# A first norm that starts from the scale alone, with its shift added as a bias, 16 conditioning blocks moved to the first mixer, and loads ordered by what releases them

## The chip, the cores and the metric

The kernel runs on one core of one Trainium2 chip, alone on it. The metric is device time in microseconds of one execution; the median of three runs is compared. Five engines work in parallel: TensorE (PE, matmuls; PEld is its weight load), VectorE (DVE), ScalarE (ACT), GpSimd (POOL) and SyncE (SP), which here issues nearly all transfers. Each engine runs its own instructions in the order in which they are written and waits on semaphores for the others.

## The reference

The input is one sequence of 256 tokens with width 1024, and a condition vector c. Twelve stages follow one another; each is x = x + gate * f(norm(x)). Eight are gated feed-forward layers (ffn) with 2752 or 2816 hidden units, and four are mixers: windowed attention beside a short gated convolution (ab), dense attention with rotary positions beside a long convolution (cd), dilated and top-k attention (hy), and sliding-window attention (sw). In the first six stages the norm is conditioned:

```
m = (silu(c) @ w_mod + b_mod).reshape(3, 3, D)        # one such m for each of the two layers
adaln_in(x, g, m, i) = rmsnorm(x, g) * (1 + m[i, 1]) + m[i, 0]
x = x + 0.5 * m[0, 2] * swiglu(adaln_in(x, norm_g[0], m, 0), w1, w3, w2)
swiglu(h, w1, w3, w2) = (silu(h @ w1) * (h @ w3)) @ w2
```

So each of the 18 groups of m (a shift, a scale or a gate of 1024 numbers) is a product of the condition with a 1024 x 1024 matrix of 4.2 MB. The last six stages have norms without a condition.

## The kernel before

**Layout and weights.** Everything is held transposed, 128 features on the partitions and 256 tokens along the row, in KD = 8 pieces. The weights come as one stream of 192 triples t of three blocks (128 x 1024 f32, 0.5 MB). In an ffn, step j of 22 uses triple FIRST[i] + j: blocks 0 and 1 are 128 columns of w1 and w3, block 2 is 128 rows of w2. Blocks 0 and 1 (the pair) land in `land`, block 2 in `land_d`, two slots each. Every product is made from bf16 halves: ScalarE writes the high half of a block into `ring_hi` (L1237), VectorE subtracts and writes the low half into `ring_lo` (L1714, "split" below), and `product` makes three matmuls, high x high, low x high, high x low (L478 to L480). The order of the splits is one list written out by hand, SPLITS, made of BEGIN, then for each stage ENTRY, STEPS or OWN, and LEAVE; ScalarE and VectorE both follow it.

**An ffn step.** TensorE makes 48 matmuls into one of three banks `pw` (`up`), ScalarE takes SiLU, VectorE multiplies (gu, L1793), ScalarE writes the high half `a_hi`, VectorE the low half `a_lo` (L1795), and two steps later TensorE adds the step's product with block 2 into `acc` (`down`, 24 matmuls).

**The conditioning blocks.** Group g, block k of w_mod is loaded into one of MODR = 4 slots of `modw`; VectorE multiplies it with the condition and sums along the row in one instruction (`mod_block`, L1603). A slot is loaded again when its last block has been used (`mod_used`). Groups 0 and 1, the shift and the scale of the first norm, are computed before anything else; 48 blocks (groups 2 to 7) are spread over 20 steps of stage 0, and the others over stages 2, 3 and 5.

**The first norm.** VectorE waits for group 1, splits pair 0, then writes h = x * scale * root (L1693) for piece after piece; ScalarE adds the shift and writes `h_hi` (L1211), VectorE the low half `h_lo` (L1698). TensorE's first step waits for them. In stages 2, 3 and 5 (RAW) the first two steps already run on an input without shift, and the shift's product with the weights is made by matmuls of one column into `pssq` (`shift_products`) and joins as the bias of SiLU and gate.

**SP's queue.** One loop over the triples issues the conditioning blocks of that step, the third block of triple t + 1 and the pair of triple t + 3. Each waits for the split that frees its slot, and all behind it in the queue wait too:

```
                    for g, k in mods[n] if n < len(mods) else []:
                        load_mod(g, k)
                    if t == 0:
                        load_pair(2)
                    load_down(t + 1)
                    load_pair(t + 3)
```

**The first mixer (ab, stage 1)** projects 18 chunks into two banks, which ScalarE evacuates (L1327) between the splits of later triples; VectorE squares the query and key pieces for the head norms (L1818), splits, waits for the roots, scales them (L1823) and goes on through the pairs of heads. In the sliding-window mixer (sw, stage 10) ScalarE splits three triples before its first exponentials; the normalised rows are transposed by TensorE (L740).

## Time and profile before

| | |
|---|---|
| median of 3 runs | 1894.96 us (1894.03 to 1899.43) |
| the profiled execution | 1900.21 us |
| its span, first to last instruction | 1898.4 us |
| mean granted TensorE clock | 0.989 of 2.4 GHz |
| transfers over the span | 423.01 MB, mean 223 GB/s |

A profile row of the timeline gives the start and the duration in microseconds from the start of the span, the engine, the line of the kernel, the operation, the tile that it writes, and in brackets how long its engine had stood idle and what ended that. Rows with xN merge N instructions. Rows of windows give a stretch, its length, the busy time and count of PE, PEld, DVE, ACT and POOL, then the granted clock, the DMA engines' busy share and GB/s.

### The profile page before, as it was taken

Reading aid. Unit: us, or ns where it says so; the run is one execution under the profiler, and the core shown is the slowest. Engines: PE = TensorE matmul, PEld = TensorE weight load, DVE = VectorE, ACT = ScalarE, POOL = GpSimd, SP = SyncE. Lnnn points to the kernel's source line nnn. Section 1 sums busy time; section 2 is a strip of 40 time slices with the busy share of each in tenths; the row PEclk is TensorE's granted clock in tenths of the full one; section 3 lists DMA queues with packets and bytes.
Section 4 is the critical chain, followed back from the end, with each engine's and each line's share of the span. In section 5 each row is a group of like instructions: output and inputs, shape, how many; then the busy total and the mean of one; then the engine's idle time right before and its main releaser. Section 6 shows DMA issues by size and latency. Waiting matters only on the chain.

```text
span 1898.4 us, 39377 instructions
## 1 busy us (share of the span) xinstructions
PE 1828.6 (96%) x16704; PEld 1598.1 (84%) x16704; DVE 1402.7 (74%) x2247; ACT 987.8 (52%) x1633; POOL 6.6 (0%) x15
## 2 busy tenths in 40 slices
PE   3999999999999999999999999999999999899998
PEld 2888687888888887788888888888888888778887
DVE  6899757898889977686677667867667766658664
ACT  3544556544655455364455446566446444556443
POOL 0000000000000000000000000000000000000000
PEclk7999999999999999999999999999999999999999
DMA  8999544898589943467756664266665666415661
GB/s 321 385 377 372 209 162 152 308 331 302 188 324 375 374 147 123 156 208 240 240 190 217 203 202 170 101 224 212 200 201 186 215 202 203 158 67 200 211 205 52
DMA packets 84810, 423.01 MB, mean 223 GB/s; under 512 B 9347, under 2 KB 9523, under 8 KB 57339
## 3 DMA queue, kind: packets, MB, share of 16 engines
q1 hardware_dynamic: 82700, 412.56, 61.5%
q0 software_dynamic: 1936, 7.95, 1.2%
q8 instruction: 132, 2.16, 0.5%
q14 instruction: 42, 0.34, 0.1%
HBM read 419.34 MB, written 1.13 MB: 221 GB/s over the span
## 4 chain that ended last, share of the span: by engine, by line
PE 74%; DVE 4%; ACT 2%; DMA 1%; issue 1%; SPq 0%; DVEq 0%; ACTq 0%
PE pw L478 15%; PE pw L480 15%; PE pw L479 15%; PE acc L478 8%; PE acc L480 8%; PE acc L479 8%; PE acc L740 1%; DVE ring_lo L1714 1%; DMA land_d<-stream 1%; PE acc L759 1%; DVE gu L1861 0%; PE pw L910 0%; PE pssq L549 0%; PE pw L720 0%; ACT prob L1280 0%
## 5 line engine op out<-in xcount | busy, mean ns | idle before, releaser
L478 PE MATMUL pw<-h_hi,ring_hi 128*128 128x256 bf16 x3128 | 854.9, 273 | 26.5 <-DVE h_lo L1698 18.7
L480 PE MATMUL pw<-h_hi,ring_lo 128*128 128x256 bf16 x3128 | 854.7, 273 | 0.0
L479 PE MATMUL pw<-h_lo,ring_hi 128*128 128x256 bf16 x3128 | 854.6, 273 | 0.0
L1714 DVE TENSOR_TENSOR ring_lo<-land,ring_hi 128x1024 bf16<-128x1024 f32 x422 | 498.3, 1219 | 40.6 <-ACT ring_hi L1237 40.1
L1237 ACT ACTIVATE ring_hi<-land 128x1024 bf16<-128x1024 f32 x422 | 422.1, 1044 | 94.6 <-DMA land<-stream 60.7
L478 PE MATMUL acc<-a_hi,ring_hi 128*128 128x256 bf16 x1408 | 384.5, 273 | 3.5 <-DVE a_lo L1795 3.5
L480 PE MATMUL acc<-a_hi,ring_lo 128*128 128x256 bf16 x1408 | 384.6, 273 | 0.0
L479 PE MATMUL acc<-a_lo,ring_hi 128*128 128x256 bf16 x1408 | 384.6, 273 | 0.0
L478 PEld LDWEIGHTS pw<-h_hi,ring_hi 128*128 128x128 bf16 x3128 | 306.5, 98 | 78.1 <-DVE h_lo L1698 20.8
L479 PEld LDWEIGHTS pw<-h_lo,ring_hi 128*128 128x128 bf16 x3128 | 306.7, 98 | 36.3 <-issue 0.3
L480 PEld LDWEIGHTS pw<-h_hi,ring_lo 128*128 128x128 bf16 x3128 | 306.8, 98 | 36.1
L1714 DVE TENSOR_TENSOR ring_lo<-land_d,ring_hi 128x1024 bf16<-128x1024 f32 x209 | 255.6, 1223 | 67.5 <-ACT ring_hi L1237 67.4
L1237 ACT ACTIVATE ring_hi<-land_d 128x1024 bf16<-128x1024 f32 x209 | 218.2, 1044 | 43.3 <-DMA land_d<-stream 43.2
L1251 ACT ACTIVATE gu<-gu 128x256 f32<-128x256 f32 x88 | 36.7, 417 | 286.7 <-DVE gu L1786 286.7
L1603 DVE SCALAR_TENSOR_TENSOR modw<-modw,condb 128x1024 f32<-128x1024 f32 x144 | 171.2, 1220 | 15.4 <-DMA modw<-wmod 14.9
L1256 ACT ACTIVATE a_hi<-gu 128x256 bf16<-128x256 f32 x176 | 73.3, 416 | 174.4 <-DVE gu L1793 170.9
L478 PEld LDWEIGHTS acc<-a_hi,ring_hi 128*128 128x128 bf16 x1408 | 138.1, 98 | 19.9 <-DVE a_lo L1795 3.8
L479 PEld LDWEIGHTS acc<-a_lo,ring_hi 128*128 128x128 bf16 x1408 | 138.1, 98 | 16.2
L480 PEld LDWEIGHTS acc<-a_hi,ring_lo 128*128 128x128 bf16 x1408 | 138.0, 98 | 16.1
L1795 DVE TENSOR_TENSOR a_lo<-gu,a_hi 128x256 bf16<-128x256 f32 x170 | 72.4, 426 | 82.0 <-ACT a_hi L1256 82.0
L1786 DVE TENSOR_TENSOR gu<-pw,rs 128x512 f32<-128x512 f32 x88 | 60.7, 690 | 90.9 <-PE pw L480 90.9
L1254 ACT ACTIVATE gu<-pw 128x256 f32<-128x256 f32 x82 | 30.7, 374 | 112.4 <-PE pw L480 112.4
(296 smaller groups left out, 1679.7 us busy)
## 6 DMA issues: line engine op xcount, KB each, us to landing
land<-stream SPq DMA_DIRECT2D x211, 1024.0 KB, 5.7
land_d<-stream SPq DMA_DIRECT2D x209, 512.0 KB, 4.3
modw<-wmod SPq DMA_DIRECT2D x144, 512.0 KB, 7.3
biasT<-bias_rows POOLq DMA_DIRECT2D x3, 1536.0 KB, 10.9
biasT<-bias_rows POOLq DMA_DIRECT2D x1, 3072.0 KB, 18.6
cst_s<-cst SPq DMA_DIRECT2D x1, 1792.0 KB, 12.0
x<-xT SPq DMA_DIRECT2D x1, 1024.0 KB, 9.9
out<-proj SPq DMA_DIRECT2D x4, 256.0 KB, 2.1
```

What stands on the lines that cost most here:

```text
L478: mm(o, lhs[0], rhs[0], start=start, stop=False, skip_group_check=True)
L479: mm(o, lhs[0], rhs[1], start=False, stop=False, skip_group_check=True)
L480: return mm(o, lhs[1], rhs[0], start=False, stop=stop, skip_group_check=True)
L740: m = mm(acc[:, o:o + P], (pb_cd if kind == "cd" else pb)[g % 2][:, a, tt, kt * P:(kt + 1) * P], turner[:, a, tt, :], start=(kt == tt == 0 ...
L1237: fn(ring_hi[:, t % RING, b, :], land[:, t % LAND, b, :] if b < 2 else land_d[:, DOWN_NO[t] % LAND, :], ACT.Copy).then_inc(hi_ready, 1)
L1251: fn(sig[:, j % 2, :], sig[:, j % 2, :], ACT.Silu).then_inc(silu_done, 1)
L1254: fn(sig[:, j % 2, :], pw[j % (LAG + 1)][:, 0:S], ACT.Silu).then_inc(silu_done, 1)
L1256: fn(a_hi[:, j % (LAG + 1), :], act_in[:, j % 2, :], ACT.Copy).then_inc(a_hi_ready, 1)
L1603: v.scalar_tensor_tensor(modw[:, k % MODR, :], modw[:, k % MODR, :], 1.0, condb[:], ALU.mult, ALU.mult, accum_out=macc[:, g % 2, k:k + 1]) ...
L1714: v.tensor_tensor(ring_lo[:, t % RING, b, :], land[:, t % LAND, b, :] if b < 2 else land_d[:, DOWN_NO[t] % LAND, :], ring_hi[:, t % RING, ...
L1786: v.tensor_tensor(gu[:, j % 2], pw[j % (LAG + 1)][:].rearrange("p (b s) -> p b s", b=2), rs[:].unsqueeze(1).to_broadcast([P, 2, S]), ALU.m ...
L1795: v.tensor_tensor(a_lo[:, j % (LAG + 1), :], act_in[:, j % 2, :], a_hi[:, j % (LAG + 1), :], ALU.subtract).then_inc(act_ready, 1)
```

## The change

Group 0 is now the scale and group 1 the shift (the host swaps them). The first norm waits for group 0 alone; its three first steps (UNSHIFTED = 3) run on h without shift (`up_plain`), and the shift's products with their weights (`shift0_products`) become the bias of SiLU and gate (`gated_plain`). From step 3 on the hidden state with shift is used (`hidden_plain`). Pair 0 is loaded and split first, and the order of the first splits is new. The eight shift blocks stand between the splits of pairs 1 and 2. Groups 6 and 7 (16 blocks) move from stage 0 to three places of the first mixer (`mods_ab`), in slots of which two lie in the unused end of `biasT`. SP's order is no longer a fixed pattern: `load_groups` sorts all loads by the split after which their slot is free. Two loads of constants move to later steps of stage 0.

```
-MOD0 = 2
+MOD0 = 1
+UNSHIFTED = 3
+AB_MODS = ((2, 2, 6), (3, 2, 6), (8, 1, 4))
...
-        entry.append([(f + 2, 0), (f + 2, 1)] if kind == "ffn" else [(f + 1, 2)])
+        entry.append([] if i == 0 else [(f + 2, 0), (f + 2, 1)] if kind == "ffn" else [(f + 1, 2)])
...
+            if i == 0:
+                steps[0, 0] = steps[0, 0][1:] + steps[0, 0][:1]
...
-BEGIN = [(0, 0), (0, 1), (1, 0), (1, 1), (0, 2)]
+BEGIN = [(0, 0), (0, 1), (1, 0), (1, 1), (2, 0), (2, 1), (0, 2)]
...
-MOD_AT = {0: [[]] + spread(2, 8, 20) + [[]], 2: [[]] * 3 + spread(8, 12, 17) + [[]] * 2,
+MOD_AT = {0: [[]] * 3 + spread(2, 6, 18) + [[]], 2: [[]] * 3 + spread(8, 12, 17) + [[]] * 2,
...
+SHIFT0 = {1: [(1, k) for k in range(4)], 2: [(1, k) for k in range(4, KD)]}
+_ab = iter([(g, k) for g in (6, 7) for k in range(KD)])
+MOD_AB = {(back, b): [next(_ab) for _ in range(count)] for back, b, count in AB_MODS}
+
+
+def load_groups():
+
+    freed = [(SPLIT_NO[t - LAND, 1], 0, "pair", t) for t in range(LAND + 1, NT)]
+    freed += [(SPLIT_NO[DOWN_TRIPLES[n - LAND], 2] if n >= LAND else 0, 0, "down", t) for t, n in DOWN_NO.items() if n]
+    ahead = {(g, k): 0 for g in range(MOD0) for k in range(KD)}
+    for t in SHIFT0:
+        for g, k in SHIFT0[t]:
+            ahead[g, k] = SPLIT_NO[t, 1]
+    for (back, b), some in MOD_AB.items():
+        for g, k in some:
+            ahead[g, k] = SPLIT_NO[FIRST[1] + back, b]
+    for i in MOD_AT:
+        if i == 2:
+            for g, k in ((g, k) for some in MOD_AB.values() for g, k in some):
+                freed.append((max(SPLIT_NO[STEPS[0, NFF - 1][-1]], ahead[g - (k < MODR), (k - MODR) % KD]), 1, "mod", (g, k)))
+        for j, some in enumerate(MOD_AT[i]):
+            for g, k in some:
+                ahead[g, k] = SPLIT_NO[STEPS[i, j][0]] - 1
+                early = SPLIT_NO[STEPS[i, max(j - 3, 0)][-1]]
+                freed.append((max(early, ahead[g - (k < MODR), (k - MODR) % KD]), 1, "mod", (g, k)))
+    freed.sort(key=lambda load: load[0:2])
+    groups, at = {}, 0
+    for i, (_, blocks) in enumerate(STAGES):
+        for n in range(-(-blocks // 3)):
+            end = at
+            while end < len(freed) and freed[end][0] <= SPLIT_NO.get((FIRST[i] + n + 1, 1), len(SPLITS)):
+                end += 1
+            groups[i, n] = [load[2:] for load in freed[at:end]]
+            at = end
+    assert at == len(freed)
+    return groups
+
+
+LOADS = load_groups()
...
+        def mod_slot(g, k):
+
+            if g in (6, 7) and k % MODR < 2:
+                return biasT[:].rearrange("p h c -> p (h c)")[:, 4096 + k % MODR * D:4096 + (k % MODR + 1) * D]
+            return modw[:, k % MODR, :]
...
-            for k in range(4):
+            load_pair(0)
+            for k in range(2):
                 load_mod(0, k)
             sp.dma_start(x[:], xT).then_inc(x_in, 16)
             sp.dma_start(par_s[:, 0:PAR_FIRST], par[:, 0:PAR_FIRST]).then_inc(par_in, 16)
-            for k in range(4, KD):
+            for k in range(2, KD):
                 load_mod(0, k)
+            load_pair(1)
             for k in range(4):
                 load_mod(1, k)
-            load_pair(0)
+            load_pair(2)
             for k in range(4, KD):
                 load_mod(1, k)
-            load_pair(1)
             load_down(0)
-            sp.dma_start(par_s[:, PAR_FIRST:PAR_W], par[:, PAR_FIRST:PAR_W]).then_inc(rest_in, 16)
-            sp.dma_start(oh_s[0:33, :], cst0[0:33, 0:HOT]).then_inc(cst0_in, 16)
             for i, (kind, blocks) in enumerate(STAGES):
...
-                    for g, k in mods[n] if n < len(mods) else []:
-                        load_mod(g, k)
-                    if t == 0:
-                        load_pair(2)
-                    load_down(t + 1)
-                    load_pair(t + 3)
-                    if i == 0 and n == 1:
+                    for what, which in LOADS[i, n]:
+                        if what == "mod":
+                            load_mod(*which)
+                        elif what == "pair":
+                            load_pair(which)
+                        else:
+                            load_down(which)
...
+                def up_plain(j):
+
+                    for b in range(2):
+                        await_triple(t0 + j, b + 1)
+                        for k in range(KD):
+                            if j == b == 0:
+                                pe.wait_ge(plain_ready, k + 1)
+                            m = product(pw[j][:, b * S:(b + 1) * S], weights(t0 + j, b, k, slice(0, P)), [raw_hi[:, k, :], raw_lo[:, k, :]],
+                                        start=(b == 0 and k == 0), stop=(k == KD - 1))
+                    m.then_inc(gu_ready, 1)
+
+                def shift0_products(j):
+
+                    pe.wait_ge(shift0_ready, 1)
+                    if j:
+                        pe.wait_ge(bias0_out, 1)
+                    for b in range(2):
+                        await_triple(t0 + j, b + 1)
+                        for k in range(KD):
+                            o = S + 2 * j + b
+                            m = product(pssq[:, o:o + 1], weights(t0 + j, b, k, slice(0, P)), [shift0[:, 0, k:k + 1], shift0[:, 1, k:k + 1]],
+                                        start=(j < 2 and b == 0 and k == 0), stop=(k == KD - 1))
+                    return m
...
+                    if i == 0 and j < UNSHIFTED:
+                        up_plain(j)
+                        if j == UNSHIFTED - 1:
+                            shift0_products(0).then_inc(bias0_mm, 1)
+                            for later in range(1, UNSHIFTED):
+                                m = shift0_products(later)
+                            m.then_inc(bias0_mm, 1)
...
+            def norm_plain():
+
+                for k in range(KD):
+                    act.wait_ge(affine_ready, k + 1)
+                    fn(raw_hi[:, k, :], h[:, k, :], ACT.Copy).then_inc(plain_hi_ready, 1)
+                warm(ACT.Silu)
+                split_high(BEGIN[2:])
+                act.wait_ge(shift0_ready, 1)
+
+            def hidden_plain(ks):
+
+                for k in ks:
+                    fn(h_hi[:, k, :], h[:, k, :], ACT.Identity, bias=modT[:, 1, k:k + 1]).then_inc(h_hi_ready, 1)
...
+                if i == 0 and j < UNSHIFTED:
+                    if j == 0:
+                        hidden_plain(range(4))
+                    act.wait_ge(gu_ready, j + 1)
+                    act.wait_ge(bias0_out, min(j, 1) + 1)
+                    fn(sig[:, j % 2, :], pw[j][:, 0:S], ACT.Silu, bias=bias0[:, 2 * j:2 * j + 1]).then_inc(silu_done, 1)
...
+                if i == j == 0:
+                    hidden_plain(range(4, KD))
...
+            def mods_ab(back, b=2):
+
+                for g, k in MOD_AB[back, b]:
                     mod_block(g, k)
...
+            def norm_plain():
+
+                dve.wait_ge(mod_done, 1)
+                done(v.scalar_tensor_tensor(ada[:, 0, :], modT[:, 0, :], 1.0, pa("ng1", 0, KD), ALU.add, ALU.mult))
+                dve.wait_ge(root_ready, ROOT["norm", 0])
+                for k in range(KD + 2):
+                    if k < KD:
+                        v.scalar_tensor_tensor(h[:, k, :], x[:, k, :], ada[:, 0, k:k + 1], rs[:], ALU.mult, ALU.mult).then_inc(affine_ready, 1)
+                    if k >= 2:
+                        dve.wait_ge(plain_hi_ready, k - 1)
+                        v.tensor_tensor(raw_lo[:, k - 2, :], h[:, k - 2, :], raw_hi[:, k - 2, :], ALU.subtract).then_inc(plain_ready, 1)
+                split_low(BEGIN[2:4])
+                for g, k in SHIFT0[1]:
+                    mod_block(g, k)
+                split_low(BEGIN[4:6])
+                for g, k in SHIFT0[2]:
+                    mod_block(g, k)
+                dve.wait_ge(mod_done, 2)
+                done(v.tensor_copy(shift0[:, 0, :], modT[:, 1, :]))
+                v.tensor_tensor(shift0[:, 1, :], modT[:, 1, :], shift0[:, 0, :], ALU.subtract).then_inc(shift0_ready, 1)
+
+            def hidden_plain(ks):
+
+                for k in ks:
+                    dve.wait_ge(h_hi_ready, k + 1)
+                    v.scalar_tensor_tensor(h_lo[:, k, :], h[:, k, :], modT[:, 1, k:k + 1], h_hi[:, k, :],
+                                           ALU.add, ALU.subtract).then_inc(h_ready, 1)
...
+                def gated_plain(j):
+
+                    if j == 0:
+                        hidden_plain(range(3))
+                    if j < 2:
+                        dve.wait_ge(bias0_mm, j + 1)
+                        o, w = (0, 2) if j == 0 else (2, 2 * UNSHIFTED - 2)
+                        v.tensor_copy(bias0[:, o:o + w], pssq[:, S + o:S + o + w]).then_inc(bias0_out, 1)
+                        dve.wait_ge(bias0_out, j + 1)
+                    dve.wait_ge(silu_done, j + 1)
+                    if j > LAG:
+                        dve.wait_ge(triple_used, j - LAG)
+                    v.scalar_tensor_tensor(act_in[:, j % 2, :], pw[j][:, S:2 * S], bias0[:, 2 * j + 1:2 * j + 2], sig[:, j % 2, :],
+                                           ALU.add, ALU.mult).then_inc(gated_ready, 1)
+                    if j == 0:
+                        hidden_plain(range(3, 4))
+                    dve.wait_ge(a_hi_ready, j + 1)
+                    v.tensor_tensor(a_lo[:, j, :], act_in[:, j % 2, :], a_hi[:, j, :], ALU.subtract).then_inc(act_ready, 1)
+                    if j == 0:
+                        split_low(BEGIN[6:])
+                        hidden_plain(range(4, KD))
+                    split_low(STEPS[i, j])
...
+                mods_ab(3)
                 dve.wait_ge(root_ready, ROOT["ab"])
...
+                mods_ab(2)
                 head_norms(i).then_inc(qk_ready, 1)
...
+                mods_ab(8, 1)
                 split_low(LEAVE[i])
...
+FIRST_SCALE = [1, 0] + list(range(2, NMOD))
```

## Rows read from the trace of the kernel before

**Rows 1.** The page's first part: busy us (share of the span) and instructions of each engine

```profile
PE 1828.6 (96%) x16704; PEld 1598.1 (84%) x16704; DVE 1402.7 (74%) x2247; ACT 987.8 (52%) x1633; POOL 6.6 (0%) x15
```

**Rows 2.** What TensorE waited for, whole run: us in total, times, longest

```profile
PE pw L478 <- DVE h_lo L1698: 18.7, 1, 18.7
...
PE pw L478 <- ACT proj L1327: 5.2, 5, 1.3
```

**Rows 3.** Timeline of the start, VectorE and ScalarE: start, duration, [idle before]

```profile
5.25 1.06 ACT L1115 ACTIVATE condb<-condb 128x1024 f32<-128x1024 f32 x1 [3.02 <-DMA condb<-crow]
...
14.57 1.23 DVE L1603 SCALAR_TENSOR_TENSOR modw<-modw,condb 128x1024 f32<-128x1024 f32 x1 [2.85 <-DMA modw<-wmod]
...
18.48 1.23 DVE L1603 SCALAR_TENSOR_TENSOR modw<-modw,condb 128x1024 f32<-128x1024 f32 x1
...
20.40 0.42 ACT L1138 ACTIVATE rs<-rs 128x256 f32<-128x256 f32 x1
...
36.84 1.27 DVE L1693 SCALAR_TENSOR_TENSOR proj<-x,ada,rs 128x256 f32<-128x256 f32 x3
...
45.11 2.36 DVE L1714 TENSOR_TENSOR ring_lo<-land,ring_hi 128x1024 bf16<-128x1024 f32 x2 [1.85 <-ACT ring_hi L1237]
```

**Rows 4.** Timeline of the start, TensorE: first matmul into pw, first into acc

```profile
38.57 0.39 PE L478 MATMUL pw<-h_hi,ring_hi 128*128 128x256 bf16 x1 [18.72 <-DVE h_lo L1698]
...
56.88 0.27 PE L478 MATMUL acc<-a_hi,ring_hi 128*128 128x256 bf16 x1
```

**Rows 5.** Timeline, VectorE: a gate and the low part behind it

```profile
50.80 0.41 DVE L1793 TENSOR_TENSOR gu<-gu,pw 128x256 f32<-128x256 f32 x1
51.69 0.43 DVE L1795 TENSOR_TENSOR a_lo<-gu,a_hi 128x256 bf16<-128x256 f32 x1 [0.48 <-ACT a_hi L1256]
```

**Rows 6.** Timeline, TensorE: first and last of 48 shift products of a later norm

```profile
321.36 0.17 PE L478 MATMUL pssq<-shift,ring_hi 128*128 128x1 bf16 x1
...
322.54 0.16 PE L480 MATMUL pssq<-shift,ring_lo 128*128 128x1 bf16 x1
```

**Rows 7.** End of stage 0: VectorE's last gate, TensorE's wait, four us by windows

```profile
211.76 0.41 DVE L1793 TENSOR_TENSOR gu<-gu,pw 128x256 f32<-128x256 f32 x1
...
213.14 0.28 PE L478 MATMUL acc<-a_hi,ring_hi 128*128 128x256 bf16 x1 [3.47 <-DVE a_lo L1795]
...
214.00:218.00 4.00, 4.00 (x26) 3.07 (x25) 2.66 (x6) 2.18 (x5) 0.00 (x0) 0.65 0.88 336
```

**Rows 8.** Timeline of the first mixer: VectorE, ScalarE, TensorE

```profile
243.94 1.49 DVE L1818 TENSOR_TENSOR sq<-proj 128x1280 f32<-128x1280 f32 x1 [7.70 <-ACT proj L1327]
...
257.72 1.67 DVE L1823 SCALAR_TENSOR_TENSOR proj<-proj,par_s,sq 128x256 f32<-128x256 f32 x4 [8.88 <-ACT sq L1138]
...
253.84 1.06 ACT L1237 ACTIVATE ring_hi<-land_d 128x1024 bf16<-128x1024 f32 x1 [4.91 <-DMA land_d<-stream]
...
255.31 0.27 PE L478 MATMUL pw<-h_hi,ring_hi 128*128 128x256 bf16 x1 [1.29 <-ACT proj L1327]
```

**Rows 9.** The page's DMA issues: count, KB each, median us from issue to landing

```profile
land<-stream SPq DMA_DIRECT2D x211, 1024.0 KB, 5.7
...
modw<-wmod SPq DMA_DIRECT2D x144, 512.0 KB, 7.3
```

**Rows 10.** Timeline of the cd mixer, TensorE

```profile
707.52 0.22 PE L478 MATMUL pw<-ring_hi,h_hi 128*128 128x128 bf16 x1 [0.95 <-ACT proj L1372]
```

**Rows 11.** Timeline of the sliding-window mixer, all engines, and five us by windows

```profile
1633.30 1.22 DVE L1714 TENSOR_TENSOR ring_lo<-land_d,ring_hi 128x1024 bf16<-128x1024 f32 x1
...
1642.17 0.43 SPq L405 DMA_DIRECT2D land_d<-stream  x1
...
1648.06 1.06 ACT L1237 ACTIVATE ring_hi<-land_d 128x1024 bf16<-128x1024 f32 x1 [5.23 <-DMA land_d<-stream]
...
1659.32 2.93 PE L740 MATMUL acc<-gu,prob 128*128 128x128 f32 x12 [5.37 <-DVE gu L1861]
...
1660.00:1665.00 5.00, 5.00 (x30) 4.27 (x30) 3.30 (x13) 3.93 (x13) 0.00 (x0) 0.60 0.01 3
```

More of the change, by code:

```diff
@@ L565, in up @@
                         for k in range(KD):
-                            if j == 0 and b == 0:
-                                pe.wait_ge(h_ready, KD * i + k + 1)
+                            if i == 0 and j == UNSHIFTED and b == 0:
+                                pe.wait_ge(h_ready, k + 1)
                             m = product(pw[j % (LAG + 1)][:, b * S:(b + 1) * S], weights(t0 + j, b, k, slice(0, P)), hidden(k),
@@ L578, in up_first @@
                                 await_triple(t0 + j, b + 1)
[L579 removed]
+                            m = product(pw[j % (LAG + 1)][:, b * S:(b + 1) * S], weights(t0 + j, b, k, slice(0, P)), hidden(k),
                                         start=(b == 0 and k == 0), stop=(k == KD - 1))
@@ L626, in ffn @@
                         filter_tap(TAP_AT.index(j))
-                    if j < 2 and i in RAW:
+                    if i == 0 and j < UNSHIFTED:
[5 more added lines that the diff above has]
+                            m.then_inc(bias0_mm, 1)
+                    elif j < 2 and i in RAW:
                         if j == 0:
@@ L633, in ffn @@
                             shift_products(1)
-                    elif j == (2 if i in RAW else 0):
+                    elif i and j == (2 if i in RAW else 0):
                         if f0:
@@ L1200, in norm @@
                     norm_raw(n)
+                    return
+                if n == 0:
+                    norm_plain()
                     return
@@ L1673, in norm @@
                     return
+                if n == 0:
+                    norm_plain()
+                    return
                 if n < 6:
@@ L1778, in gated_raw @@
                     split_low(STEPS[i, j])
+                def gated_plain(j):
[19 more added lines that the diff above has]
+                    split_low(STEPS[i, j])
                 def gated(j):
+                    if i == 0 and j < UNSHIFTED:
+                        gated_plain(j)
+                        return
                     if i in RAW and j < 2:
@@ L2193, in mixer_ab @@
                 pair_out(i, "ab", 3)
+                mods_ab(8, 1)
                 split_low(LEAVE[i])
             dve.wait_ge(cond_done, 1)
-            for g in range(MOD0):
-                for k in range(KD):
-                    if (g, k) == (0, KD - 1):
-                        dve.wait_ge(par_in, 16)
-                    mod_block(g, k)
+            split_low(BEGIN[0:2])
+            for k in range(KD):
+                if k == KD - 1:
+                    dve.wait_ge(par_in, 16)
+                    dve.wait_ge(x_in, 16)
+                mod_block(0, k)
             for i, (kind, blocks) in enumerate(STAGES):
```

30 lines of the change are left out of this document (15 added, 15 removed).

## The prediction, made before the changed kernel was run

> **What bounds the kernel now.** I read the page's busy shares first. TensorE is busy for 1828.6 of the 1898.4 us of the span, VectorE for 1402.7 [rows 1]: so a cheaper instruction on another engine is worth nothing by itself, and only what lets TensorE start sooner, wait less or run at its full clock counts. Next, the waits of TensorE alone. The largest is the first norm, 18.7 us, and five small ones in the first mixer come to 5.2 [rows 2]. Then the timeline around each long wait, to see what was late: VectorE with the conditioning blocks and the transfers at the start [rows 3, 4], VectorE again at the end of stage 0 [rows 7], and in the mixers ScalarE, which stands behind a third block that is still in flight [rows 8, 10, 11]. These are the four places to which the change reaches.
>
> **The start.** The host now puts the scale in group 0, so the norm waits for 8 blocks instead of 16, but pair 0 (1.05 MB) is loaded ahead of them. The transfers run at a steady rate: the condition row (0.52 MB) has landed at 5.25, and the fifth block, with 4.29 MB in all, at 14.57: 3.77 MB in 9.32 us, 0.404 MB/us [rows 3]. Through the last scale block the new order is 6.91 MB, so it lands at 5.25 + 6.39/0.404 = 21.1. VectorE takes 1.30 a block (three steps between 14.57 and 18.48 [rows 3]), so it keeps pace, and ends at 22.4; its two splits of pair 0 fit before, while blocks are still in flight. Two small instructions, 0.4 (estimate): the norm starts at 22.8. The root of the mean square, ready at 20.8 [rows 3], is no longer last but close.
>
> The Trainium skill ("DMA: Bandwidth & Descriptors", section Specifications) names some 358 GB/s as what HBM gives one core. By that figure 6.39 MB would take 17.8 us, the estimate for the norm would be 24.8, and the gain at the start 2.0 us smaller. The rows above show 404, with no other core at work, so the sum stays with them.
>
> TensorE began 1.73 after the norm (36.84 to 38.57 [rows 3, 4]), so it now begins at 24.5, 14.0 earlier. That is not the gain. There are three banks, so after steps 0, 1 and 2 TensorE must have the first gated product, and that needs the shift. I follow VectorE, which is last everywhere here:
> 22.8, plus 6.4 for the norm (36.84 to 45.11 less its idle 1.85 [rows 3]): 29.2. ScalarE still loads its table and splits: the same 1.85, 31.1. Low halves of pair 1, 2.3 (two in 2.36 [rows 3]); four shift blocks, 5.2; low halves of pair 2, 2.3; four blocks, 5.2; three small ones, 0.6: the shift is there at 46.7. The last blocks' loads go out as the slots are used and keep the same 1.3 pitch. TensorE's steps 1 and 2 (48 matmuls each, 256 columns at 2.4 GHz is 0.107, so 5.2) end at 38 and 45, inside this.
> Then 48 products of one column. They start 0.025 apart (47 steps in 1.18 us [rows 6]), 1.2 in all, beside the first shifted halves: ScalarE 0.5, then three on VectorE, to 48.5. Copy of the bias 0.15; SiLU 0.4; gate, high and low part, 1.3 (50.80 to 52.12 [rows 5]): 50.4. Low half of the first third block, now behind it, 1.2: 51.6. The other 96 products (2.4) run on TensorE in that time. So the first down product starts at 51.6 instead of 56.88 [rows 4], and the order behind it is as before: **5.3 us gained**. What comes next is in time: the low halves of pair 3 end near 55.5, needed from 54.3 to 57. Bounds: 6.5 if blocks come at their own 1.23 or less; 1.5 if TensorE's steps 1 and 2 run at 1.2 GHz and end at 50.5.
>
> **End of stage 0.** VectorE reaches the last gate at 211.76, and TensorE has stood for 3.47 us when the low part comes [rows 7]. The clock falls with it: in the 4 us from 214 the granted clock, third number from the end of that row, is 0.65 of 2.4 GHz, so another 4 x 0.35 = 1.4 us goes. With 2.4 blocks in a step VectorE has 2.4 x 1.23 + 3.5 (three low halves) + 1.3 = 7.8 us of work, beside 72 matmuls, 7.8; with 32 blocks in 18 steps it has 1.8 x 1.23 + 4.8 = 7.0. It stops being late: **4.9 gained**. Above nothing, since steps of two blocks could still end level with TensorE; below 4.9.
>
> **First mixer.** The 16 blocks go to three places of VectorE's order. It idles 7.70 and 8.88 at the first two [rows 8], and six blocks are 6.9 to 7.8. But only four slots can be loaded ahead; blocks five and six wait for slots used just before, and a block takes 7.3 from issue to landing by the page's median [rows 9]. In a queue with little else I take 5, and VectorE is 1 us late at each place; what stands behind (the squares for the head norms, the query halves, two or three low halves) is needed 3 to 4 us later. The last four stand ahead of the low halves of the next stage, where TensorE still has the whole output projection ahead. Cost taken: 0.5, up to 9 if landings take 7.3.
> The loads gain here: a third block is released one step before the pair that it now follows in SP's queue. ScalarE stood 4.91 for one, its evacuation came late, and TensorE lost 1.29 [rows 8]; there are three such, 0.81, 1.29 and 1.17, 3.3 of the 5.2 [rows 2]. **2.8 gained**.
>
> **Later mixers.** The same queue order. In the cd mixer TensorE waits 0.95 for an evacuation [rows 10], which stands behind a third block in the same way: **0.9 gained**. In the sliding-window mixer the slot of third block 186 is free at 1634.5, but its load leaves at 1642.17, behind a pair [rows 11]. ScalarE waits 5.23 for it [rows 11], and again for the next; its first exponentials come after these, and TensorE stands 5.37 [rows 11]. With the load at 1634.5, and 5.7 for the pair to land [rows 9], ScalarE has passed all three triples by 1650.4; the scores' bias then ends at 1651.7, exponentials 2.2, normalising 1.2: TensorE waits 1.3, not 5.37: 4.1. The clock of 0.60 over 5 us [rows 11] was that stall's too: 2.0. **6.1 gained**; at least 4 if the clock falls all the same. The hy mixer had no TensorE wait behind a load: nothing.
>
> **Sum.** 5.3 + 4.9 + 2.8 + 0.9 + 6.1 = 20.0. The profiled execution took 1900.21 (1898.4 is its span, 1.8 lies around it), 0.28% above the median 1894.96. 1900.2 - 20.0 = 1880.2, a ratio of 0.9895; on the median 1875.
>
> **Rivals.**
> (1) *The start gives nothing.* TensorE pauses between its early steps, for the pair and then for the shift. In this trace 3.47 and 5.37 us of standing were each followed by microseconds at 1.2 GHz [rows 7, 11]. Were steps 1 and 2 at that level, 10.2 each, the shift products would start near 50.5, and a down product at half rate eats the rest. For it: the clock is low when TensorE starts at 24.5. Against: the pauses that I compute are below 2.5 us. 1880; 17%. The Trainium skill ("TensorE: Matmul & The Clock Gate", section on HAM oscillation) says that short bursts with waits between them keep a kernel at half rate; by that rule this case holds, and the trace agrees for the two long stalls only.
> (2) *The mixers don't gain.* With the third block early, ScalarE stands for the next pair instead, which still leaves at the same release. For: its wait of 5.23 covers the pair's landing as well. Against: the pair is split at once in the trace, so it had landed. Without the 9.8 us: 1885; 13%.
> (3) *Blocks late in the first mixer*, landing at 7.3: the query halves come about 4 us after TensorE asks, and the pairs behind shift too: up to 9 lost, 1883; 8%.
> (4) *No change*: the start and the end of stage 0 fail together (the same VectorE queue is behind both) and the first mixer eats the rest: 1890 to 1900; 7%.
> (5) *Slower.* A third block ahead of a pair delays it by its own 0.52/0.404 = 1.3 us, and the pair is what the chunks need first. Four mixers have 35 triples: 45 us at most. It ends above the old time, by more than can be told from none, once 20 of the 35 are exposed. Against: TensorE's waits in the mixers name evacuations and not the ring. 1905; 4%.
>
> **How the numbers follow.** The sum as it stands has 51%, with 1869 to 1880 as its own range: 6.5 at the start on one side, half of it and a dearer mixer on the other. Below 1867 I leave 5%; up to 1887 the range takes in (1), (3) and most of (2), and leaves (4), (5) and a rest out. A measurement here tells 0.3% (5.7 us) from no change: the limits are 1889.3 and 1900.6. Faster 0.89: the sum and (1) to (3); same 0.07; slower 0.04.
>
> **What would show it.** The first matmul with pw as output near 24.5, the first with acc near 51.6, the shift's products between 46.7 and 51; no wait for a_lo at the end of stage 0, and the stage ended some 10 us earlier; no ScalarE wait on land_d above 2 us in the mixers; the wait at L740's counterpart at 1.3. Wrong would be: first acc matmul after 55, granted clock at 0.5 between 30 and 55, or a new TensorE wait for qk halves in the first mixer.

## The result, and the profile after

The changed kernel takes 1886.86 us (median of 6 runs, 1884.95 to 1889.23), the kernel before 1896.92 (6 runs, 1894.03 to 1899.43): ratio 0.9948, 95% interval 0.9937 to 0.996. It is faster, by 10.1 us in the medians and by 12.0 in the two profiled spans (1898.4 and 1886.4). Forecast were 20.0, a ratio of 0.9895, in a range that ended at 1887 against 1900.2 before, a ratio of 0.9931: the measured time lies outside it, and half of the gain is missing.

Line numbers have moved: the products are L533 to L535 now, a conditioning block is L1712, the low half of a triple L1855. First the waits of TensorE, whole run: us in total, times, longest.

```profile
PE pw L533 <- DVE proj L1790: 4.6, 1, 4.6
PE acc L965 <- DVE sq L1985: 4.1, 1, 4.1
PE pw L533 <- ACT proj L1438: 2.8, 3, 1.3
...
PE acc L826 <- DVE gu L2029: 1.6, 1, 1.6
```

The wait for the first norm has gone from 18.7 to 4.6 us, the evacuations of the first mixer from 5.2 to 2.8 [rows 2]. The wait of 3.47 at the end of stage 0 [rows 7] is gone, and that of the sliding-window mixer has fallen from 5.37 [rows 11] to 1.6. A new one stands second: 4.1 us for `sq`, the squares of the first mixer.

To see where the time came from I take instructions that both kernels have. First the kernel before, TensorE's timeline:

```profile
59.51 0.27 PE L478 MATMUL pw<-h_hi,ring_hi 128*128 128x256 bf16 x1
...
67.36 0.27 PE L478 MATMUL pw<-h_hi,ring_hi 128*128 128x256 bf16 x1
...
222.95 3.60 PE L494 MATMUL acc<-biasT,par_s 33*8 33x512 f32 x8
```

The same kernel, the tile `pssq` by groups (count, shortest/median/longest ns, start of the first and of the last):

```profile
L478 PE MATMUL pssq<-shift,ring_hi x96: 163/163/167, 321.4 to 819.6; 128*128 128x1 bf16 x96
...
L549 PE MATMUL pssq<-sq,ones x64: 379/379/767, 13.6 to 1891.3; 128*128 128x256 f32 x64
...
L541 PE MATMUL pssq<-ones,rs x8: 245/245/266, 1170.6 to 1645.3; 1*128 1x1 f32 x8
```

The same instructions of the changed kernel, in TensorE's timeline:

```profile
64.55 0.27 PE L533 MATMUL pw<-h_hi,ring_hi 128*128 128x256 bf16 x1
...
214.82 3.60 PE L549 MATMUL acc<-biasT,par_s 33*8 33x512 f32 x8
...
316.65 0.17 PE L533 MATMUL pssq<-shift,ring_hi 128*128 128x1 bf16 x1
```

And in its tile `pssq`:

```profile
L533 PE MATMUL pssq<-shift,ring_hi x144: 163/163/177, 45.6 to 813.7; 128*128 128x1 bf16 x144
...
L604 PE MATMUL pssq<-sq,ones x64: 379/379/766, 13.4 to 1879.3; 128*128 128x256 f32 x64
...
L596 PE MATMUL pssq<-ones,rs x8: 245/245/266, 1164.8 to 1639.4; 1*128 1x1 f32 x8
```

The differences of these times, from one to the next, are the parts of the gain:

| stretch | before | changed | gained | forecast |
|---|---|---|---|---|
| start, to `pw` of step 4, the fifth | 67.36 | 64.55 | 2.8 | 5.3 |
| rest of stage 0, to the bias rows | 222.95 | 214.82 | 5.3 | 4.9 |
| first mixer, to the shift of stage 2 | 321.36 [rows 6] | 316.65 | -3.4 | 2.8 |
| stages 2 to 5 with the cd mixer | 819.6 | 813.7 | 1.2 | 0.9 |
| up to the sliding-window mixer | 1645.3 | 1639.4 | 0.0 | 0 |
| that mixer and the rest | 1891.3 | 1879.3 | 6.1 | 6.1 |

The sum is 12.0. Four of six rows are within 0.4 us of the forecast. The first mixer misses by 6.2 us, the start by 2.5.

**The first mixer.** The timeline of the changed kernel, of VectorE, TensorE, SP and GpSimd:

```profile
227.01 0.33 SPq L449 DMA_DIRECT2D land<-stream  x1
228.14 0.33 SPq L458 DMA_DIRECT2D land_d<-stream  x1
229.29 1.47 SPq L441 DMA_DIRECT2D biasT<-wmod  x2
...
227.72 0.93 POOL L516 DMA_DIRECT2D biasT<-bias_rows  x1 [1.61 <-DMA bias_rows<-biasT]
...
238.57 1.22 DVE L1712 SCALAR_TENSOR_TENSOR biasT<-biasT,condb 128x1024 f32<-128x1024 f32 x1 [5.88 <-DMA biasT<-wmod]
...
241.48 1.22 DVE L1712 SCALAR_TENSOR_TENSOR biasT<-biasT,condb 128x1024 f32<-128x1024 f32 x1 [1.68 <-DMA biasT<-wmod]
...
242.63 1.48 DVE L1985 TENSOR_TENSOR sq<-proj 128x1280 f32<-128x1280 f32 x1
...
244.26 4.02 PE L965 MATMUL acc<-sq,cst_s 128*128 128x256 f32 x10 [4.12 <-DVE sq L1985]
```

Blocks five and six were issued from 229.29 on and used at 238.57 and 241.48: 9.3 us and some 11 after their issue. VectorE stood 5.88 and 1.68 us before them. The squares stand behind them, and TensorE stood 4.12 us for the squares. Ahead of block five in the transfers stand a pair (1.05 MB), a third block (0.52) and, at the same time, the bias table that GpSimd moves (1.57). With its own 0.52 that is 3.7 MB; at the 370 GB/s of the first window below I estimate 10 us for it. The windows (stretch, length, busy time and count of PE, PEld, DVE, ACT and POOL, granted clock, DMA share, GB/s):

```profile
228.00:240.00 12.00, 12.00 (x135) 10.90 (x133) 5.93 (x11) 6.32 (x10) 0.65 (x1) 1.00 0.99 370
240.00:244.00 4.00, 0.14 (x2) 0.00 (x0) 2.52 (x3) 1.05 (x2) 0.00 (x0) 1.00 0.90 338
244.00:250.00 6.00, 5.74 (x27) 4.59 (x28) 5.96 (x10) 1.65 (x2) 0.00 (x0) 0.72 0.68 228
```

The DMA engines are full for 12 us, and after the stall the granted clock is 0.72 over 6 us, which is another 1.7.

In the kernel before TensorE had no wait there. The squares begin at 243.94 [rows 8], last 1.49 and so end at 245.43, and TensorE multiplies them only 3.6 us later:

```profile
249.07 2.32 PE L879 MATMUL acc<-sq,cst_s 128*128 128x256 f32 x10
```

**The start.** TensorE's timeline in the changed kernel:

```profile
24.74 0.37 PE L533 MATMUL pw<-proj,ring_hi 128*128 128x256 bf16 x1 [4.60 <-DVE proj L1790]
...
45.62 0.18 PE L533 MATMUL pssq<-shift,ring_hi 128*128 128x1 bf16 x1 [1.22 <-DVE shift L1799]
...
51.19 0.37 PE L533 MATMUL acc<-a_hi,ring_hi 128*128 128x256 bf16 x1 [0.55 <-DVE ring_lo L1855]
...
56.26 0.42 PE L533 MATMUL pw<-h_hi,ring_hi 128*128 128x256 bf16 x1
```

Its windows there, the clock third from the end:

```profile
44.00:46.00 2.00, 0.78 (x19) 0.49 (x18) 1.46 (x5) 1.01 (x2) 0.00 (x0) 1.00 1.06 436
46.00:48.00 2.00, 1.03 (x42) 0.97 (x40) 1.35 (x4) 1.71 (x6) 0.00 (x0) 0.72 1.01 426
48.00:50.00 2.00, 2.00 (x78) 2.00 (x79) 1.40 (x4) 1.38 (x4) 0.00 (x0) 0.50 0.96 401
...
54.00:56.00 2.00, 2.00 (x11) 1.38 (x10) 2.00 (x3) 0.00 (x0) 0.00 (x0) 0.50 0.23 45
```

The first down product starts at 51.19 instead of 56.88 [rows 4], 5.7 earlier; 51.6 was forecast. But from 47 to 57 the granted clock is 0.50 (1.2 GHz): the down step takes 5.07 us (51.19 to 56.26) where 2.63 is its time at full clock (56.88 [rows 4] to 59.51 in the kernel before). 2.4 us are given back there, and 0.4 in the step behind it. The clock fell at 47, behind the first 48 one-column products (45.62 on) and two waits of 0.94 and 1.22 us, and before the 96 others began at 47.94.

### The profile page after: what moved, and what is told of

Its sections match the earlier page's. It is cut to its first block, busy times and chain, and to the rows that moved or that the text cites. A ratio compares the mean times of both kernels' runs of the same rounds, so it can differ in the third digit from the quotient of the medians.

```text
span 1886.4 us, 39693 instructions
## 1 busy us (share of the span) xinstructions
PE 1833.0 (97%) x16848; PEld 1601.2 (85%) x16848; DVE 1405.1 (74%) x2259; ACT 987.3 (52%) x1641; POOL 6.6 (0%) x15
## 4 chain that ended last, share of the span: by engine, by line
PE 75%; DVE 4%; ACT 2%; issue 1%; DVEq 0%; ACTq 0%
PE pw L533 16%; PE pw L534 16%; PE pw L535 16%; PE acc L533 8%; PE acc L534 8%; PE acc L535 8%; PE acc L826 1%; DVE ring_lo L1855 1%; PE acc L845 1%; PE pw L806 0%; PE pw L996 0%; DVE gu L2029 0%; PE pssq L604 0%; PE acc L581 0%; ACT prob L1391 0%
## 5 line engine op out<-in xcount | busy, mean ns | idle before, releaser
L533 PE MATMUL pw<-h_hi,ring_hi 128*128 128x256 bf16 x3080 | 840.2, 273 | 6.3 <-DVE biasT L2092 1.7
L534 PE MATMUL pw<-h_lo,ring_hi 128*128 128x256 bf16 x3080 | 839.7, 273 | 0.0
L535 PE MATMUL pw<-h_hi,ring_lo 128*128 128x256 bf16 x3080 | 839.6, 273 | 0.0
L1855 DVE TENSOR_TENSOR ring_lo<-land,ring_hi 128x1024 bf16<-128x1024 f32 x422 | 498.0, 1218 | 42.5 <-ACT ring_hi L1340 42.3
L533 PE MATMUL acc<-a_hi,ring_hi 128*128 128x256 bf16 x1408 | 384.9, 273 | 0.5 <-DVE ring_lo L1855 0.5
L535 PE MATMUL acc<-a_hi,ring_lo 128*128 128x256 bf16 x1408 | 384.9, 273 | 0.0
L533 PEld LDWEIGHTS pw<-h_hi,ring_hi 128*128 128x128 bf16 x3080 | 301.4, 98 | 55.6 <-issue 12.6
L534 PEld LDWEIGHTS pw<-h_lo,ring_hi 128*128 128x128 bf16 x3080 | 301.5, 98 | 35.6 <-issue 0.6
L535 PEld LDWEIGHTS pw<-h_hi,ring_lo 128*128 128x128 bf16 x3080 | 301.4, 98 | 35.0
L1855 DVE TENSOR_TENSOR ring_lo<-land_d,ring_hi 128x1024 bf16<-128x1024 f32 x209 | 255.4, 1222 | 62.8 <-ACT ring_hi L1340 62.7
L1340 ACT ACTIVATE ring_hi<-land_d 128x1024 bf16<-128x1024 f32 x209 | 217.8, 1042 | 11.3 <-DMA land_d<-stream 11.3
L1712 DVE SCALAR_TENSOR_TENSOR modw<-modw,condb 128x1024 f32<-128x1024 f32 x136 | 161.5, 1219 | 4.5 <-DMA modw<-wmod 4.4
L533 PEld LDWEIGHTS acc<-a_hi,ring_hi 128*128 128x128 bf16 x1408 | 138.1, 98 | 16.9 <-issue 0.6
L535 PEld LDWEIGHTS acc<-a_hi,ring_lo 128*128 128x128 bf16 x1408 | 138.2, 98 | 16.4
```

Of the source, the lines that this page charges most:

```text
L533: mm(o, lhs[0], rhs[0], start=start, stop=False, skip_group_check=True)
L534: mm(o, lhs[0], rhs[1], start=False, stop=False, skip_group_check=True)
L535: return mm(o, lhs[1], rhs[0], start=False, stop=stop, skip_group_check=True)
L1340: fn(ring_hi[:, t % RING, b, :], land[:, t % LAND, b, :] if b < 2 else land_d[:, DOWN_NO[t] % LAND, :], ACT.Copy).then_inc(hi_ready, 1)
L1712: v.scalar_tensor_tensor(mod_slot(g, k), mod_slot(g, k), 1.0, condb[:], ALU.mult, ALU.mult, accum_out=macc[:, g % 2, k:k + 1]).then_inc(mo ...
L1855: v.tensor_tensor(ring_lo[:, t % RING, b, :], land[:, t % LAND, b, :] if b < 2 else land_d[:, DOWN_NO[t] % LAND, :], ring_hi[:, t % RING, ...
```

## The experiments

Each ran beside the kernel before, on the same chip; ratios are to that. Two theories stood at the beginning: blocks five and six, late in the first mixer, cost what is missing there, and the low clock of the start costs what is missing there. The rivals: the new order of the loads does the harm in the mixer, and VectorE sets the start whatever the clock.

**Six slots instead of four.** Blocks five and six get room of their own (in `KR` and `KI`, which nothing else uses before 266) and are loaded during stage 0.

```
+OWN_SLOT = [(6, 4), (6, 5)]
...
+            if (g, k) in OWN_SLOT:
+                return (KR, KI)[k - 4][:].rearrange("p t c -> p (t c)")
```

> The changed kernel; blocks five and six of the first mixer's first place get slots of their own and are loaded during stage 0 with the other four. Theory A (their late landing stops VectorE, it stops TensorE for 4.1 us, and the clock falls): no wait of VectorE before the squares, no TensorE wait for sq, granted clock 1.0 at 240 to 250, 5 to 6 us less than the changed kernel, about 1881. Rival B (the loss is the work of six blocks or the new load order): 0 to 2 us less, 1885 or more. Rival C (the wait passes on to the next place, where the blocks are loaded beside the bias table): TensorE waits for the query pieces at 255, 2 to 4 us less, about 1884.

1880.99 us, ratio 0.9915 (0.9902 to 0.9929). VectorE and TensorE in the first mixer:

```profile
236.66 1.49 DVE L1997 TENSOR_TENSOR sq<-proj 128x1280 f32<-128x1280 f32 x1 [0.30 <-ACT proj L1446]
...
250.71 1.23 DVE L1724 SCALAR_TENSOR_TENSOR modw<-modw,condb 128x1024 f32<-128x1024 f32 x1 [3.94 <-DMA modw<-wmod]
...
255.26 0.48 PE L814 MATMUL pw<-proj 64*128 64x256 f32 x1 [1.12 <-DVE proj L2005]
```

The squares now wait 0.30, for the projection, and TensorE not at all for them; the granted clock is 1.00 from 240 to 250. So theory A holds for the first place; and rival C in part for the second: its own blocks five and six come late (3.94), and TensorE stands 1.12 for the query pieces.

**Four blocks at each place**, twelve in all; the other four go back to stage 0.

```
-AB_MODS = ((2, 2, 6), (3, 2, 6), (8, 1, 4))
+AB_MODS = ((2, 2, 4), (3, 2, 4), (8, 1, 4))
...
+    if first == 2:
+        blocks += [(6, k) for k in range(4)]
...
```

> The changed kernel with 12 blocks in the first mixer, four at each place, and the other four in stage 0 (36 blocks in 18 steps). Theory A: the same gain in the first mixer as with slots of their own, 5 to 6 us; two blocks a step still leave VectorE in time at the end of stage 0: about 1881. Rival B (two blocks a step make VectorE late again at the end of stage 0): TensorE waits 1 to 3.5 us for the last low part, the clock falls after it, 1883 to 1886.

1879.50 us, ratio 0.9907 (0.9892 to 0.9922). TensorE and VectorE:

```profile
215.08 3.60 PE L551 MATMUL acc<-biasT,par_s 33*8 33x512 f32 x8
...
235.54 1.49 DVE L1987 TENSOR_TENSOR sq<-proj 128x1280 f32<-128x1280 f32 x1 [2.40 <-ACT proj L1440]
...
240.23 2.32 PE L967 MATMUL acc<-sq,cst_s 128*128 128x256 f32 x10
...
242.94 1.23 DVE L1714 SCALAR_TENSOR_TENSOR modw<-modw,condb 128x1024 f32<-128x1024 f32 x1 [0.21 <-DMA modw<-wmod]
...
308.74 0.17 PE L535 MATMUL pssq<-shift,ring_hi 128*128 128x1 bf16 x1
```

The mixer takes 93.7 us (215.08 to 308.74), where the changed kernel takes 101.8 and the kernel before 98.4. No block of the mixer is awaited for more than 0.21 us (1.1 us in the second profile of this version, and TensorE does not wait for it). The squares end at 237.03, 3.2 us before TensorE takes them. Stage 0 with two blocks a step ends as early as with 1.8 (215.08 and 214.82), so rival B falls.

**The table later.** GpSimd's transfer waits until the six blocks have been used.

```
+            pool.wait_ge(mod_used, 6 * KD + 6)
             for sets, before in (([(0, 0, 8)], None), ...
```

> The changed kernel, in which GpSimd's transfer of the first mixer's bias table (1.5 MB, which no one needs before 262) waits until the six blocks of the first place have been used. Theory A (blocks five and six are late because the table's transfer takes the bandwidth beside them): they land 3 to 4 us earlier, TensorE's wait for the squares falls from 4.1 to 1 us or less, 1882 us. Rival B (they are late because they queue behind the pair and the third block): they land at most 1 us earlier, 1886 or more. Rival C: the table itself comes late and the scores' bias waits for it, as late as before or later.

1889.39 us, ratio 0.9954 (0.9942 to 0.9967): no better than the changed kernel; the two intervals overlap. Timeline of VectorE and TensorE:

```profile
237.88 1.23 DVE L1713 SCALAR_TENSOR_TENSOR biasT<-biasT,condb 128x1024 f32<-128x1024 f32 x1 [3.81 <-DMA biasT<-wmod]
...
255.60 1.22 DVE L1713 SCALAR_TENSOR_TENSOR modw<-modw,condb 128x1024 f32<-128x1024 f32 x1 [5.59 <-DMA modw<-wmod]
...
260.16 0.79 PE L807 MATMUL pw<-proj 64*128 64x256 f32 x1 [5.32 <-DVE proj L1994]
```

Block five is awaited 3.81 us instead of 5.88, block six not any more, and TensorE's wait for the squares falls to 0.44. But the table then takes the bandwidth beside the blocks of the second place, and TensorE stands 5.32 us there. So the table is some 2 us of the lateness of block five; no run separates what is left into the pair, the third block and the block's own transfer. None of the three expectations was right as a whole: theory A had the wait for the squares and not the time, rival B the time and not the 2 us. A later table moves the wait on to the next place.

**The order of the loads alone**, on the kernel before.

```
-                    for g, k in mods[n] if n < len(mods) else []:
-                        load_mod(g, k)
...
+                    for what, which in LOADS[i, n]:
```

> The kernel before with one part of the change: the loads in the order of what releases them; start, first norm and conditioning blocks as before. Theory A (the order is worth what the later mixers gained, and does no harm in the first one): the first mixer gains 0.5 to 2.5 us, cd 1.1, sliding window 6.1, the end of stage 0 stays late; 1887 to 1889 us on a median before of 1896.9. Rival B (the loss in the first mixer comes from the order, whose pairs leave later): the first mixer loses 2 us or more here too, about 1892. Rival C (the gain in the sliding-window mixer needs the rest of the change): above 1894.

1889.54 us, ratio 0.9961 (0.9948 to 0.9973). TensorE's timeline:

```profile
224.64 3.60 PE L522 MATMUL acc<-biasT,par_s 33*8 33x512 f32 x8
...
318.31 0.17 PE L506 MATMUL pssq<-shift,ring_hi 128*128 128x1 bf16 x1
```

The first mixer takes 93.7 us, 4.7 less than before: rival B falls, the order does no harm there and brings more than theory A's 2.5. From stage 2 on the whole gain of the changed kernel is there (span 1888.1 - 318.3 = 1569.8; before 1898.4 - 321.4 = 1577.0, changed 1886.4 - 316.7 = 1569.7). Stage 0 loses 1.7: at its beginning TensorE waits 4.1 us for VectorE, which stands 9.6 for the first conditioning block, issued behind a pair, a third block and a load of constants. Therefore once more, **with the constants at the later steps** where the change has them.

> The run with the order of the loads alone, plus the two loads of constants in the later steps of stage 0 where the change has them (before, one stood ahead of the first conditioning blocks of stage 0; they came 9.6 us late and TensorE waited 4.1 us at 72). Theory A (VectorE with 2.4 blocks a step bounds the end of stage 0 whatever the queue does): the wait of 4.1 goes, but TensorE waits 3 us or more for the last low part again, and the stage ends near its old 222 us: 1888 to 1890 us. Rival B (the transfers made it late): no wait above 1 us, the stage ends 4 to 5 us earlier, 1884 to 1885.

1893.19 us, ratio 0.9971 (0.9959 to 0.9982), and its stage 0 is the slowest of all: the bias rows start at 228.56. TensorE's timeline at its end:

```profile
218.22 0.40 PE L507 MATMUL acc<-a_hi,ring_hi 128*128 128x256 bf16 x1 [6.57 <-DVE a_lo L1824]
```

And the waits of VectorE from 60 to 212 (us, times, longest):

```profile
DVE modw L1632 <- DMA modw<-wmod: 11.7, 3, 7.5
```

VectorE stands 11.7 us for blocks, which the new order puts behind pairs and third blocks, and at the end of the stage TensorE stands 6.57 for it. The constants were some 2 us of the first wait, which is still 7.5 without them. The cause is theory A's, its numbers are not: it gave 1888 to 1890 us and a stage end near 222. With 48 blocks VectorE has next to no slack in stage 0, time to spare against TensorE: in this stretch it never stands for TensorE or for the SiLU behind it, so what it loses comes out at the end. In the changed kernel it has slack. The same view of the changed kernel:

```profile
DVE gu L1960 <- ACT gu L1363: 13.6, 14, 2.0
```

It waits 13.6 us for ScalarE's SiLU, which is to say for TensorE.

**The start: the pauses filled.** TensorE makes 35 matmuls of 256 columns in its four pauses; nobody reads them.

```
+                def fill(j, n):
+                    for _ in range(n):
+                        mm(acc[:, 0:S], weights(t0 + j, 0, 0, slice(0, P))[0], raw_hi[:, 0, :], start=True, stop=True)
...
+                        fill(j, (0, 8, 11)[j])
...
```

> The changed kernel; TensorE makes 35 more matmuls of 256 columns, whose results nobody reads, in its four pauses of the start: 8 before step 2, 11 before the first shift products, 9 and 7 around the later ones. Theory A (the pauses bring the clock down): granted clock near 1.0 from 44 to 57, the first down products at full rate, 2.5 us less than the changed kernel, about 1884.4. Rival B (the one-column products bring it down): clock 0.5 from 48 on as before, 1886.5 to 1887.5. Rival C (VectorE sets the time there whatever the clock): clock at 1.0, but less than 1 us gained.

1886.76 us, ratio 0.9946 (0.9934 to 0.9959): no change. Windows of this run:

```profile
50.00:52.00 2.00, 2.00 (x76) 1.97 (x73) 1.91 (x4) 1.63 (x5) 0.00 (x0) 1.00 0.62 258
52.00:54.00 2.00, 2.00 (x14) 1.42 (x12) 2.00 (x6) 2.00 (x3) 0.00 (x0) 0.66 0.41 51
54.00:56.00 2.00, 2.00 (x11) 1.43 (x10) 2.00 (x2) 1.22 (x2) 0.00 (x0) 0.50 0.55 219
```

TensorE has no pause from 40 on, and the clock falls all the same, between 52 and 54, behind the 96 one-column products (49.28 to 51.68). So a fall needs no pause, which is rival B's cause. But the pauses have a part in the changed kernel: with them filled the clock stays up through the first 48 products, falls at 52.6 instead of 47, and is low for 3.4 us instead of 10. No run has the pauses without the products, so how much of the changed kernel's low clock either makes alone is open.

**The products spread.** Half of the 96 alternate with matmuls that nobody reads, half stand between the down products, six after each three.

```
+                            fill(2, int(j == 1))
...
                         down(j - LAG, k)
+                        if i == 0 and j == UNSHIFTED - 1:
+                            m = shift0_late(k)
```

> The changed kernel with the pauses of the start filled, and the 96 later one-column products no longer in one burst: 48 of them alternate with 16 matmuls of 256 columns that nobody reads, the other 48 stand between the products of the first down step. Theory A (the burst of one-column products brings the clock down): granted clock near 1.0 from 44 to 60; from the first shift product to the first down step of the third bank 2 us less than in the changed kernel; 1885 us. Rival B (the clock falls all the same, by something else): clock 0.5 for 4 us or more after 50, 1886.5 to 1888. Rival C: the clock stays up and the time is the same, since VectorE's splits set it.

1886.16 us, ratio 0.9939 (0.9927 to 0.9952). Windows of this run:

```profile
52.00:54.00 2.00, 2.00 (x38) 1.85 (x37) 2.00 (x5) 2.00 (x3) 0.00 (x0) 1.00 0.62 127
54.00:56.00 2.00, 2.00 (x39) 1.84 (x38) 2.00 (x3) 0.58 (x1) 0.00 (x0) 1.00 0.37 147
```

The clock stays at 1.00 from 40 to 70: the burst of the 96 was the cause of the fall that was left with the pauses filled. The time does not follow: with the 48 products between its own the down step takes 3.82 us (51.89 to 55.71), 1.2 more than at full clock, where the low clock made it 4.0 to 5.1 in the two profiles of the changed kernel. Against the changed kernel no difference in time can be told. The same **with four blocks at each place**:

> Twelve blocks in the first mixer, four at each place, and the spread products of the run before. If the two are independent: 1877.5 us, 2 us less than with four at each place alone (1879.5). If the clock of the start was not worth anything: 1879 to 1880.

1879.45 us, ratio 0.9902 (0.989 to 0.9915), as without the spread products, and as the second expectation has it. The cure costs about as much as the low clock.

**The changed kernel, and four at each place, once more**, side by side:

> The changed kernel once more, beside the two runs below. 1886 to 1888 us. Its profiled execution shows whether the early norm of the first one (22.98, against 24.4 in three variants with the same start) was its luck: theory, near 24.4 here, with the first acc matmul near 52.6; rival, 23.0 again.

> Twelve blocks in the first mixer, four at each place, once more: 1879 to 1881 us, 6 to 8 us below the changed kernel of the same call. Rival (the first measurement was luck): less than 4 us below it.

1886.77 (ratio 0.9948, 0.9933 to 0.9963) and 1879.15 us (ratio 0.9909, 0.9891 to 0.9927): 7.6 us apart, intervals that do not meet. In this second profile of the changed kernel the norm began at 24.54 instead of 22.98, and the first down product at 52.32. Step 3, behind it, began at 56.33, against 56.26 in the first profile, since the low clock ended sooner. So the start gains 3.2 us at that point (59.51 less 56.3), by a late norm and a short low clock or by an early norm and a long one. Four more profiles have the same start (six slots, the table later, four blocks twice): the norm begins at 23.86 to 24.53, the first down product at 51.84 to 52.81, step 3 at 55.77 to 57.88. The gain at step 3 is thus 1.6 to 3.7 us, and the first profile has the earliest norm of the six. What the start gains or loses reaches the end of the stage: from step 4 to the bias rows it is 150.3 us in both profiles of the changed kernel (64.55 to 214.82 and 64.19 to 214.45). So the rival that VectorE sets the time there whatever the clock falls.

**The start undone**, with all else as in the version with four at each place: both groups first, norm with its shift.

> The kernel with four blocks at each place, but with the start of the kernel before: both groups first, the norm with its shift, no one-column products; order of the loads, place of the constants, 36 blocks in stage 0 as there. Theory A (the new start brings its first down product 5 us earlier, and the low clock behind it takes half of that back): 2 to 4 us more than with the new start, 1882 to 1884 us. Rival B (the start brings what was forecast): 5 us more or above, 1885. Rival C (it brings nothing, since VectorE sets the end of stage 0 anyway): less than 1 us more.

1883.14 us, ratio 0.9929 (0.9914 to 0.9944), beside 1879.15 with the new start: 4.0 us in the medians, though the intervals of the two ratios overlap. TensorE's timeline:

```profile
217.72 3.60 PE L542 MATMUL acc<-biasT,par_s 33*8 33x512 f32 x8
```

Stage 0 ends at 217.72, and at 213.90 in the run of four at each place beside it: 3.8 us. Theory A: the start is worth about 4 in this pair, where 5.3 was forecast; of the six profiles above, the one in this pair has the best start.

## Why the prediction was half right

**The step that failed is the cost of the moved blocks in the first mixer.** "In a queue with little else I take 5, and VectorE is 1 us late at each place", and from it "Cost taken: 0.5, up to 9 if landings take 7.3". The queue had 3.1 MB else: the pair and the third block stand in the change's list of loads, and the bias table stood in the trace of before as GpSimd's transfer; none of them was counted. The landing took 9.3 and 11 us. VectorE stood 7.6 us for the two blocks, and its squares began at 242.63, 7.3 later than the run with four blocks would have them (235.54, in a stage that begins 0.26 later). The cost was 101.8 - 93.7 = 8.2 us; 93.7 is the mixer both with no block in it and with twelve. That is rival 3 ("up to 9 lost"), which had 8%; only the place differs, the squares and not the query halves. The slack that the prediction counted on, 3 to 4 us, was there: 3.6 in the kernel before and 3.2 with four blocks. A lateness of 1 us would have cost nothing; one of 7.3 left TensorE standing for 4.1, and the low clock behind it took 1.7 more.

**The start: near the forecast up to the first down product, wrong behind it.** 51.6 was forecast; 51.19 came, and 51.84 to 52.81 in five more profiles of the same start, so that the first one, ahead of the forecast, was lucky. The norm began 0.2 to 1.7 us after the forecast 22.8: the sum took 404 GB/s throughout, and from 15 to 20 the windows show 351 in the first profile of the changed kernel and 323 in the second. "The order behind it is as before" left out that the clock was low there. Rival 1 said it ("a down product at half rate eats the rest"), but tied it to steps 1 and 2, which ran at full clock. The 144 one-column products, 3.6 us of work, were costed at their length alone, and the sum gave the short pauses around them, which rival 1 names, no price; behind the two the clock was low from 47 to 57. The sign that the prediction named for being wrong, a clock of 0.5 between 30 and 55, came. What is left of 5.3 is 1.6 to 3.7 us in the six profiles and 4 in the medians of the pair with the start undone. The Trainium skill ("TensorE: Matmul & The Clock Gate", section on HAM oscillation) puts such half-rate stretches down to waits between bursts; here the clock fell without any wait once the pauses were filled, and stayed up when the one-column products were spread, so by the measurement waits are not the only cause.

**The other terms held.** End of stage 0: 5.3 for 4.9, and the reason is shown: VectorE, with next to no slack at 48 blocks, stands 13.6 us for SiLU at 32, and the run with the start undone, with 36 blocks behind the old start, ends the stage 5.2 us earlier than the kernel before (217.72 against 222.95; first down product 56.97 against 56.88). The order of the loads: 4.7 (in the run with the order alone) for 3.3 in the first mixer, 1.2 for 0.9 in cd, 6.1 for 6.1 in the sliding-window mixer, where TensorE's wait is 1.6 for a forecast of 1.3; ScalarE's waits for third blocks are down to one, 11.3 us at the start; VectorE's low half of that block, at 49.82, does not wait for it. Rival 2 falls, and so do 4 and 5.

With the twelve blocks at four to a place the span is 1878.5 in one profile, 19.9 us below that of the kernel before. That this is the forecast sum is luck: the start gives less and the first mixer more, and the medians are 17.7 apart (1897.22 and 1879.50). This version beats both kernels.

## What to carry to other kernels

Work moved to another stage brings its transfers along: before calling its landing short, add up all bytes that the stretch must move, those of other engines' queues too, and divide by the rate that the windows show. Move only as many blocks to a place as there are slots to load ahead. And cost a burst of one-column matmuls, and short pauses beside it, by what the clock does behind them, not by their length alone.

## What the hardware showed that was not expected

A burst of one-column matmuls lowers TensorE's clock although the engine counts as busy. In the run with the pauses filled TensorE is busy 2.00 of each 2 us from 44 to 56, and the clock is 0.50 behind the burst of 96; with the 96 spread it stays at 1.00.

The same stall is followed by a low clock in one execution and not in the next. Before the cd mixer's bias products TensorE waits 2.8 us in every run; over the 10 us from 760 the granted clock is 0.83 in the first profile of the changed kernel and 1.00 in the second, which is 1.7 us. The windows of the two:

```profile
760.00:770.00 10.00, 10.00 (x38) 5.15 (x37) 6.84 (x15) 3.78 (x6) 0.00 (x0) 0.83 0.31 105
...
760.00:770.00 10.00, 10.00 (x47) 5.14 (x45) 7.51 (x17) 3.59 (x6) 0.00 (x0) 1.00 0.30 105
```

The profiled executions lie 3.3 us (1900.21, before) and 1.3 us (1888.18, changed) above their medians, which is why the spans say 12.0 and the medians 10.1; how much of that such places are is open.
